# Two norms' per-token factors multiplied in behind the projections that read them, with the squares added on GpSimd and gates and values scaled per token

## The chip, the cores and the metric

The kernel runs on one NeuronCore of one Trainium2 chip. The metric is the device time in microseconds (us) of the whole program, the median of several executions. The engines are PE (TensorE, matrix multiply; PEld is its weight load), DVE (VectorE), ACT (ScalarE), POOL (GpSimd) and SP (SyncE, which only issues transfers). Each works through its own instructions in program order and waits on semaphores.

## The reference, cut to what matters

A decoder trunk of two layers over 256 tokens of width 1024, in float32: a gated linear recurrence with a dense SwiGLU, then a sparse attention with a mixture of eight experts. The change touches the dense SwiGLU and the projections for keys, values, queries and gates:

```python
def rmsnorm(x, g):
    y = xf * lax.rsqrt(jnp.mean(xf * xf, axis=-1, keepdims=True) + NORM_EPS)
    return (y * g.astype(jnp.float32)).astype(x.dtype)
def swiglu(x, w_gu, w_down):
    gate, up = jnp.split(x @ w_gu, 2, axis=-1)
    return (jax.nn.silu(gate) * up) @ w_down
...
    h = h + hgrn2_mixer(rmsnorm(h, norm_mix_g[0]), ...)     # ends in the projection "mixA"
    h = h + swiglu(rmsnorm(h, norm_ffn_g[0]), ffn_w_gu[0], ffn_w_down[0])
    kv = (rmsnorm(h, kv_norm_g) @ w_kv)                      # keys and values of three branches
    hn = rmsnorm(h, norm_mix_g[1])
    proj = hn @ b_w_in[0]       # queries, and sigmoid gates from its last 48 columns
    h = h + nsa_mixer(...)
    h = h + moe_swiglu(rmsnorm(h, norm_ffn_g[1]), ...)
```

The factor `rsqrt(mean(x*x) + eps)` is one number per token, so it may be multiplied in before a projection or behind it.

## The kernel before, in words

The residual `hT` stays in SBUF transposed: 8 tiles of 128 features by 256 tokens. A projection is a job of `project`: 256 output columns, that is 2 output tiles by 8 feature tiles. To hold float32 accuracy every operand is split in two rounded parts, `w_hi`/`w_lo` and `x_hi`/`x_lo`, and a job makes three sweeps of 16 matmuls of 128x256: high weights with `x_hi`, high weights with `x_lo`, low weights with `x_hi`. The first job after a norm (argument `wait_x`) waits tile pair by tile pair: for `x_hi` in the first sweep, for `x_lo` in the second.

Weights come by DMA from SP into a ring of six slots of 1 MB; ACT rounds a slot into one of three pairs (`make_hi`) and DVE makes the remainder (`make_lo`). A pair is refilled once its job is done: the end of job n lets ACT make the high part for job n+3, and DVE the low part. These refills stand at fixed places in the instruction streams of ACT and DVE, between the work on activations.

The order of jobs around the change is: `mixA` 0 to 3 (the recurrence's output projection), eleven rounds of `ga` (gate), `up` and, one round behind, `dn` (down), a small job `biasw`, then `kv0` 0 and 1, `k` 1, `v` 1, `k` 2, `v` 2 and `qB` 0 to 3. Between `mixA` and `ga` 0, and between the last `dn` and `kv0` 0, stands a norm:

- DVE adds the projection to `hT` (`residual`), ACT squares it into `xn`, PE sums the squares over the features with a matrix of ones (`norm_sum`, 8 float32 matmuls, 16 records), ACT makes `rstd` by Ln and Exp (`norm_stats`);
- DVE multiplies `hT`, the gain and `rstd` into `xn` (`normalise_input`), ACT rounds that into `x_hi` (`norm_hi`), DVE subtracts to get `x_lo`.

The order around it is written out by hand. ACT makes a weight refill (the high part for `ga` 1, and for `k` 1 at the second norm) behind its squares, and DVE makes that pair's low part behind the last residual addition. The queries take the second norm's factor with another gain: DVE makes that `xn` during the key projections, and `x_hi`/`x_lo` are made of it behind `v` 2. POOL has in this stretch two transfers that write and read back a bias table through DRAM, and eight that shift keys and values.

## Time and profile before

| | us |
|---|---|
| median of 3 runs | 1623.19 (1622.04 to 1623.97) |
| the profiled execution | 1627.96 |
| its span, first to last instruction | 1626.2 |
| PE busy | 1561.4 |
| DVE busy | 1195.7 |
| ACT busy | 1019.0 |
| POOL busy | 122.8 |

The stages by time from the span's start: recurrence up to 181.6, dense SwiGLU to 385.3, keys, values and queries to about 480, attention to about 597, and from there the mixture of experts. A busy PE is not a PE at its peak, since matmuls are pipelined; what counts here is when each job starts, and at which of its two levels (1.2 or 2.4 GHz, shown as 0.50 and 1.00) its clock was granted.

### The profile page before, as it was taken

Reading aid. Unit: us, or ns where it says so; the run is one execution under the profiler, and the core shown is the slowest. Engines: PE = TensorE matmul, PEld = TensorE weight load, DVE = VectorE, ACT = ScalarE, POOL = GpSimd, SP = SyncE. Lnnn points to the kernel's source line nnn. Section 1 sums busy time; section 2 is a strip of 40 time slices with the busy share of each in tenths; the row PEclk is TensorE's granted clock in tenths of the full one; section 3 lists DMA queues with packets and bytes.
Section 4 is the critical chain, followed back from the end, with each engine's and each line's share of the span. In section 5 each row is a group of like instructions: output and inputs, shape, how many; then the busy total and the mean of one; then the engine's idle time right before and its main releaser. Section 6 shows DMA issues by size and latency. Waiting matters only on the chain.

```text
span 1626.2 us, 23519 instructions
## 1 busy us (share of the span) xinstructions
PE 1561.4 (96%) x8964; PEld 1364.3 (84%) x8964; DVE 1195.7 (74%) x1050; ACT 1019.0 (63%) x993; POOL 122.8 (8%) x138
## 2 busy tenths in 40 slices
PE   8998899998998988999999999999999999999995
PEld 8997899997987778888888888888888888888884
DVE  6854454444544545888898898898898898898897
ACT  6743433334544654777777777777777777777774
POOL 0500000000111213400000000000000000001000
PEclk9999899999997999999999999999999999999998
DMA  9740355557972003999999999999999999999992
GB/s 303 243 157 1 106 175 188 182 181 148 246 224 89 1 1 144 376 380 336 391 376 339 390 376 341 373 382 351 383 379 342 387 370 347 384 372 348 409 374 97
DMA packets 174138, 446.98 MB, mean 275 GB/s; under 512 B 10915, under 2 KB 72572, under 8 KB 174082
## 3 DMA queue, kind: packets, MB, share of 16 engines
q1 hardware_dynamic: 169506, 430.00, 72.7%
q0 software_dynamic: 3680, 13.44, 3.8%
q10 hardware_dynamic: 896, 2.76, 0.4%
q8 instruction: 40, 0.66, 0.2%
q14 instruction: 16, 0.13, 0.0%
HBM read 433.32 MB, written 11.01 MB: 273 GB/s over the span
## 4 chain that ended last, share of the span: by engine, by line
PE 92%; DVE 2%; ACT 2%; issue 2%; DMA 1%; POOL 0%; ACTq 0%; POOLq 0%; DVEq 0%
PE ps L1609 89%; PE ps L1998 2%; ACT arena L1090 1%; DMA silu_g<-arena 0%; DVE xn L1250 0%; DVE arena L1417 0%; DVE arena L1420 0%; DMA arena<-item_rows,arena 0%; PE ps L1854 0%; DMA arena<-in_norm_mix_g 0%; ACT arena L1106 0%; PE ps L1620 0%; DVE arena L1399 0%; ACT x_hi L906 0%; ACT x_hi L922 0%
## 5 line engine op out<-in xcount | busy, mean ns | idle before, releaser
L552 DVE TENSOR_TENSOR w_lo<-ring,w_hi 128x2048 fp32r<-128x2048 f32 x339 | 774.2, 2291 | 123.9 <-ACT w_hi L548 123.0
L548 ACT ACTIVATE w_hi<-ring 128x2048 fp32r<-128x2048 f32 x339 | 650.9, 1920 | 258.2 <-PE ps L1609 256.4
L1609 PE MATMUL ps<-w_hi,x_hi 128*128 128x512 f32 (+1 forms) x1056 | 336.7, 383 | 2.7 <-DVE x_lo L1500 2.7
L1609 PE MATMUL ps<-w_hi,x_lo 128*128 128x512 f32 (+1 forms) x1056 | 333.9, 380 | 0.0
L1609 PE MATMUL ps<-w_lo,x_hi 128*128 128x512 f32 (+1 forms) x1056 | 284.1, 380 | 0.0
L501 DVE TENSOR_TENSOR w_lo<-ring,w_hi 128x2048 fp32r<-128x2048 f32 x67 | 153.2, 2292 | 135.6 <-ACT w_hi L495 135.5
L1609 PEld LDWEIGHTS ps<-w_hi,x_lo 128*128 128x128 f32 x1056 | 198.8, 188 | 37.5
L1609 PEld LDWEIGHTS ps<-w_lo,x_hi 128*128 128x128 f32 x1056 | 198.8, 188 | 37.5
L1609 PEld LDWEIGHTS ps<-w_hi,x_hi 128*128 128x128 f32 x1056 | 197.0, 188 | 38.3 <-issue 2.9
L1609 PE MATMUL ps<-w_hi,hid 128*128 128x512 f32 x768 | 191.5, 392 | 0.0
L495 ACT ACTIVATE w_hi<-ring 128x2048 fp32r<-128x2048 f32 x67 | 127.5, 1908 | 63.8 <-PE ps L1609 59.8
L1609 PEld LDWEIGHTS ps<-w_hi,hid 128*128 128x128 f32 x768 | 143.1, 188 | 28.9
L1609 PE MATMUL ps<-arena 128*128 128x128 f32 (+3 forms) x848 | 126.5, 297 | 15.2 <-ACT arena L1106 5.8
L1609 PEld LDWEIGHTS ps<-arena 128*128 128x128 f32 (+3 forms) x848 | 107.2, 188 | 34.4 <-issue 30.9
L1609 PE MATMUL ps<-x_hi,w_hi 128*128 128x256 f32 x800 | 114.7, 296 | 17.0 <-ACT x_hi L906 15.8
L1609 PEld LDWEIGHTS ps<-x_hi,w_hi 128*128 128x128 f32 x800 | 105.7, 200 | 23.3 <-issue 16.6
L1609 PE MATMUL ps<-x_lo,w_hi 128*128 128x256 f32 x800 | 106.9, 288 | 0.0
L1609 PE MATMUL ps<-x_hi,w_lo 128*128 128x256 f32 x800 | 104.4, 284 | 0.0
L1609 PE MATMUL ps<-w_lo,hid 128*128 128x512 f32 x384 | 102.9, 390 | 0.0
L1609 PEld LDWEIGHTS ps<-x_lo,w_hi 128*128 128x128 f32 x800 | 102.5, 197 | 0.0
L1609 PEld LDWEIGHTS ps<-x_hi,w_lo 128*128 128x128 f32 x800 | 99.7, 192 | 0.1
L1609 PEld LDWEIGHTS ps<-w_lo,hid 128*128 128x128 f32 x384 | 72.1, 188 | 15.1
(249 smaller groups left out, 1141.6 us busy)
## 6 DMA issues: line engine op xcount, KB each, us to landing
ring<-in_moe_w_gu SPq DMA_DIRECT2D x224, 1024.0 KB, 6.0
ring<-in_moe_w_down SPq DMA_DIRECT2D x112, 1024.0 KB, 5.9
ring<-in_ffn_w_gu SPq DMA_DIRECT2D x22, 1024.0 KB, 5.1
ring<-in_a_w_in SPq DMA_DIRECT2D x16, 1024.0 KB, 11.0
ring<-in_ffn_w_down SPq DMA_DIRECT2D x11, 1024.0 KB, 5.0
ring<-in_w_kv SPq DMA_DIRECT2D x6, 1024.0 KB, 5.0
ring<-in_a_w_out SPq DMA_DIRECT2D x4, 1024.0 KB, 5.2
ring<-in_b_w_in SPq DMA_DIRECT2D x4, 1024.0 KB, 5.3
```

The costliest lines, as they stand in the source:

```text
L495: eng.activation(w_hi[:, m, :], src, ACT.Copy).then_inc(hi_ready[m], 1)
L501: eng.tensor_tensor(w_lo[:, m, :], ring[:, RAW[name][0], :], w_hi[:, m, :].bitcast(F32), ALU.subtract).then_inc(lo_ready[m], 1)
L548: eng.activation(w_hi[:, m % PAIRS, :], ring[:, m % RING, :], ACT.Copy).then_inc(hi_ready[m % PAIRS], 1)
L552: eng.tensor_tensor(w_lo[:, m % PAIRS, :], ring[:, m % RING, :], w_hi[:, m % PAIRS, :].bitcast(F32), ALU.subtract).then_inc(lo_ready[m % P ...
L1090: act.activation(v, v, ACT.Exp, bias=RM[:, s, br:br + 1], accum_out=RS[:, s, br:br + 1]).then_inc(exp_done, 1)
L1609: return pe.matmul(o, w, x, start=start, stop=stop, **kw)
L1998: last = pe.transpose(ps[:, b, P * c:P * c + P], HM[:, at:at + P], ident)
```

## The change

The two norms no longer stand in front of the projections. ACT rounds `hT` times the gain straight into `x_hi` (`scaled_hi`, 8 activations of 128x256) once all of `mixA` (or of `dn`) has been computed, and DVE makes `x_lo` with one instruction for each tile (`scaled_lo`). The squares come behind that on ACT; POOL adds the eight tiles down to two (`add_squares`), and PE sums those two (`norm_sum`) behind `up` 0, or behind `kv0` 1. The factor is then multiplied in where results leave PSUM: by DVE for gate, up, compressed keys and values, keys and queries; by ACT with a scale per token for the values and the attention's gates, for which `norm_sum(2)` also computes the factor with the tokens along the partitions (4 more matmuls of one column). The gain of the gates' input is folded into `w_gate` on POOL, and the gates' projection reads `hT`.

```diff
+            def add_squares(s):
+                pool.wait_ge(squared, 4 * s)
+                pool.tensor_tensor(xn[:, 0:4, :], xn[:, 0:4, :], xn[:, 4:8, :], ALU.add).then_inc(pool_added, 1)
+                pool.wait_ge(pool_added, s)
+                pool.tensor_tensor(xn[:, 0:2, :], xn[:, 0:2, :], xn[:, 2:4, :], ALU.add).then_inc(squares_added, 1)
+
             evacuated(pool, ("mixA", 3))
             pool.dma_start(OH, ins["bias_onehot"]).then_inc(onehot_loaded, 16)
+            add_squares(1)
             pool.wait_ge(small_loaded, 16 * 7)
...
+            mix_gain = cols[:, ROW_MIX + KC:ROW_MIX + 2 * KC]
+            pool.tensor_tensor(w_gate[:, :, :], w_gate[:, :, :], mix_gain.unsqueeze(2).to_broadcast([P, KC, 3 * HB]), ALU.mult).then_inc(gate_folded, 1)
+            pool.wait_ge(gate_folded, 1)
...
-            def norm_stats(s, sources, meanwhile=lambda: None):
-
+            def scaled_hi(sources, gain):
+
+                filled(act, (sources, 3))
                 for b in range(4):
                     evacuated(act, (sources, b))
+                    for c in (2 * b, 2 * b + 1):
+                        last = act.activation(x_hi[:, T * c:T * c + T], hT[:, c, :], ACT.Copy, scale=cols[:, gain + c:gain + c + 1])
+                    last.then_inc(x_hi_ready, 1)
+
+            def square_all():
+                for b in range(4):
                     act.activation(xn[:, 2 * b:2 * b + 2, :], hT[:, 2 * b:2 * b + 2, :], ACT.Square).then_inc(squared, 1)
-                meanwhile()
+
+            def token_factors(s):
                 b = filled(act, ("sum", s))
+                if s == 2:
+                    act.activation(tok_scale, ps[:, b, T:T + TT], ACT.Ln, bias=eps[:, :], scale=1.0 / D)
                 act.activation(rstd[:, :], ps[:, b, 0:T], ACT.Ln, bias=eps[:, :], scale=1.0 / D).then_inc(bank_free[b], 1)
                 evacuated(act, ("sum", s))
+                if s == 2:
+                    act.activation(tok_scale, tok_scale, ACT.Exp, scale=-0.5)
                 act.activation(rstd[:, :], rstd[:, :], ACT.Exp, scale=-0.5).then_inc(rstd_ready, 1)
 
...
@@ -1002,16 +1025,20 @@
...
-            norm_stats(1, "mixA", lambda: refill_after(make_hi, act, ("mixA", 3)))
-            norm_hi(1)
-            act.preload_act_table_set("silu_and_others")
+            scaled_hi("mixA", ROW_FFN)
+            square_all()
+            refill_after(make_hi, act, ("mixA", 3))
             for j in range(FFN // 256):
-                k = filled(act, ("ga", j))
+                filled(act, ("ga", j))
+                refill(make_hi, act, ("ga", j))
+                if j == 0:
+                    token_factors(1)
+                    act.preload_act_table_set("silu_and_others")
                 if j >= 2:
-                    evacuated(act, ("up", j - 2))
-                act.activation(SG[:, j % 2, :], ps[:, k, :], ACT.Silu).then_inc(bank_free[k], 1)
-                refill(make_hi, act, ("ga", j))
-                evacuated(act, ("up", j))
+                    act.wait_ge(hidden_made, j - 1)
+                evacuated(act, ("ga", j))
+                act.activation(SG[:, j % 2, :], gate_scaled[:, j % 2, :], ACT.Silu).then_inc(silu_done, 1)
+                act.wait_ge(hidden_made, j + 1)
                 if j >= 2:
                     halves_used(act, ("dn", j - 2))
                 act.activation(hid[:, j % 2, 0, :], HF[:, j % 2, :], ACT.Copy).then_inc(hid_hi, 1)
...
-            norm_stats(2, "down", lambda: refill_after(make_hi, act, ("dn", FFN // 256 - 1)))
-            norm_hi(2)
-
+            scaled_hi("down", ROW_KV)
+            square_all()
+            refill_after(make_hi, act, ("dn", FFN // 256 - 1))
 
             for b in range(2):
-                k = filled(act, ("kv0", b))
-                act.activation(raw0[:, 2 * b:2 * b + 2, :], ps[:, k, :].rearrange("p (j t) -> p j t", j=2), ACT.Copy).then_inc(bank_free[k], 1)
                 refill(make_hi, act, ("kv0", b))
+            token_factors(2)
             for br in (1, 2):
-                k = filled(act, ("k", br))
-                act.activation(ksq[br - 1], ps[:, k, :].rearrange("p (j t) -> p j t", j=2), ACT.Square).then_inc(sq_b, 1)
+                evacuated(act, ("k", br))
+                act.activation(ksq[br - 1], key_scaled[:, br - 1, :, :], ACT.Square).then_inc(sq_b, 1)
                 refill(make_hi, act, ("k", br))
                 k = filled(act, ("v", br))
-                act.activation(VB[:, br - 1, :, :], ps[:, k, :].rearrange("p (a n) -> p a n", a=TT), ACT.Copy).then_inc(bank_free[k], 1)
+                if br == 1:
+                    act.wait_ge(rstd_ready, 2)
+                for tt in range(TT):
+                    last = act.activation(VB[:, br - 1, tt, :], ps[:, k, 256 * tt:256 * tt + 256], ACT.Copy, scale=tok_scale[:, tt:tt + 1])
+                last.then_inc(bank_free[k], 1)
                 if br == 2:
-                    norm_hi(3)
+                    scaled_hi("down", ROW_MIX + KC)
                 refill(make_hi, act, ("v", br))
                 k = filled(act, ("ksum", br))
...
-                k = filled(act, ("qB", b))
+                evacuated(act, ("qB", b))
                 if b >= 2:
-                    evacuated(act, ("k", b - 1))
-                v = ps[:, k, :].rearrange("p (c t) -> p c t", c=2)
-                act.activation(QT[:, 2 * b:2 * b + 2, :], v, ACT.Copy)
-                act.activation(qsq[:, 2 * b:2 * b + 2, :], v, ACT.Square).then_inc(bank_free[k], 1)
+                    act.wait_ge(keys_scaled, b - 1)
+                act.activation(qsq[:, 2 * b:2 * b + 2, :], QT[:, 2 * b:2 * b + 2, :], ACT.Square).then_inc(query_squared, 1)
...
-            def normalise(s, dst, gain, ready):
-                dve.wait_ge(rstd_ready, s)
-                for c in range(KC):
-                    dve.scalar_tensor_tensor(dst[:, c, :], hT[:, c, :], cols[:, gain + c:gain + c + 1], rstd[:, :],
-                                             ALU.mult, ALU.mult).then_inc(ready, 1)
-
...
-            def normalise_input(s, gain):
-
-                dve.wait_ge(rstd_ready, s)
-                for b in range(5):
-                    if b < 4:
-                        for c in (2 * b, 2 * b + 1):
-                            dve.scalar_tensor_tensor(xn[:, c, :], hT[:, c, :], cols[:, gain + c:gain + c + 1], rstd[:, :],
-                                                     ALU.mult, ALU.mult).then_inc(xn_ready, 1)
-                    if b >= 1:
-                        x_lo_of((slice(512 * b - 512, 512 * b), xn[:, 2 * b - 2:2 * b, :].rearrange("p c t -> p (c t)")))
+            def scaled_lo(gain):
+
+                for b in range(4):
+                    x_pieces[0] += 1
+                    dve.wait_ge(x_hi_ready, x_pieces[0])
+                    for c in (2 * b, 2 * b + 1):
+                        last = dve.scalar_tensor_tensor(x_lo[:, T * c:T * c + T], hT[:, c, :], cols[:, gain + c:gain + c + 1],
+                                                        x_hi[:, T * c:T * c + T].bitcast(F32), ALU.mult, ALU.subtract)
+                    last.then_inc(x_lo_ready, 1)
+
+            per_token = rstd[:, :].unsqueeze(1).to_broadcast([P, 2, T])
+
+            def by_token(bank):
+                return ps[:, bank, :].rearrange("p (m t) -> p m t", m=2)
...
             residual("mixA")
-            normalise_input(1, ROW_FFN)
+            scaled_lo(ROW_FFN)
             for j in range(FFN // 256):
+                k = filled(dve, ("ga", j))
+                dve.wait_ge(rstd_ready, 1)
+                if j >= 2:
+                    dve.wait_ge(silu_done, j - 1)
+                dve.tensor_tensor(gate_scaled[:, j % 2, :].rearrange("p (m t) -> p m t", m=2), by_token(k), per_token, ALU.mult).then_inc(bank_free[k], 1)
                 refill(make_lo, dve, ("ga", j))
-                evacuated(dve, ("ga", j))
+                k = filled(dve, ("up", j))
+                dve.tensor_tensor(up_scaled[:, j % 2, :].rearrange("p (m t) -> p m t", m=2), by_token(k), per_token, ALU.mult).then_inc(bank_free[k], 1)
+                evacuated(dve, ("up", j))
                 if j >= 2:
                     dve.wait_ge(hid_hi, j - 1)
-                k = filled(dve, ("up", j))
-                dve.tensor_tensor(HF[:, j % 2, :], SG[:, j % 2, :], ps[:, k, :], ALU.mult).then_inc(bank_free[k], 1)
-                evacuated(dve, ("up", j))
+                dve.wait_ge(silu_done, j + 1)
+                dve.tensor_tensor(HF[:, j % 2, :], SG[:, j % 2, :], up_scaled[:, j % 2, :], ALU.mult).then_inc(hidden_made, 1)
+                dve.wait_ge(hidden_made, j + 1)
                 dve.wait_ge(hid_hi, j + 1)
                 dve.tensor_tensor(hid[:, j % 2, 1, :], HF[:, j % 2, :], hid[:, j % 2, 0, :].bitcast(F32), ALU.subtract).then_inc(hid_lo, 1)
                 refill(make_lo, dve, ("up", j))
...
-            normalise_input(2, ROW_KV)
-            dve.wait_ge(x_lo_ready, x_pieces[0])
+            scaled_lo(ROW_KV)
             for b in range(2):
                 refill(make_lo, dve, ("kv0", b))
-
-            normalise(2, xn, ROW_MIX + KC, xn_ready)
+                dve.wait_ge(rstd_ready, 2)
+                k = filled(dve, ("kv0", b))
+                dve.tensor_tensor(raw0[:, 2 * b:2 * b + 2, :], by_token(k), per_token, ALU.mult).then_inc(bank_free[k], 1)
+            dve.tensor_scalar(tok_minus, tok_scale, -1.0, None, ALU.mult)
             for br in (1, 2):
+                k = filled(dve, ("k", br))
+                dve.tensor_tensor(key_scaled[:, br - 1, :, :], by_token(k), per_token, ALU.mult).then_inc(bank_free[k], 1)
+                evacuated(dve, ("k", br))
                 refill(make_lo, dve, ("k", br))
                 if br == 2:
                     filled(dve, ("v", 2))
-                    input_lo(xn)
+                    scaled_lo(ROW_MIX + KC)
                 refill(make_lo, dve, ("v", br))
 
...
+                last.then_inc(keys_scaled, 1)
+            def query_scaled(b):
+                k = filled(dve, ("qB", b))
+                dve.tensor_tensor(QT[:, 2 * b:2 * b + 2, :], by_token(k), per_token, ALU.mult).then_inc(bank_free[k], 1)
+
+            query_scaled(0)
             refill(make_lo, dve, ("qB", 0))
-
             for s in range(2):
-                dve.wait_ge(shifted, 16 * 4 * (s + 1) if s == 1 else 16 * 8)
+                dve.wait_ge(shifted, 16 * 8)
...
+                query_scaled(s + 1)
+            query_scaled(3)
...
             def norm_sum(s):
                 b = free_bank(pe, ("sum", s))
-                for c in range(KC):
-                    if c % 2 == 0:
-                        pe.wait_ge(squared, 4 * (s - 1) + c // 2 + 1)
-                    last = mm(ps[:, b, 0:T], ones, xn[:, c, :], c == 0, c == KC - 1)
+                pe.wait_ge(squares_added, s)
+                for c in range(2):
+                    last = mm(ps[:, b, 0:T], ones, xn[:, c, :], c == 0, c == 1)
+                if s == 2:
+                    for tt in range(TT):
+                        for c in range(2):
+                            last = mm(ps[:, b, T + tt:T + tt + 1], xn[:, c, P * tt:P * tt + P], ones[:, 0:1], c == 0, c == 1)
                 last.then_inc(bank_full[b], 1)
...
-            norm_sum(1)
...
-            for n in range(4):
-                free_bank(pe, ("down", n))
             for j in range(FFN // 256 + 1):
                 if j < FFN // 256:
                     project(("ga", j), j == 0)
                     project(("up", j), False)
+                if j == 0:
+                    norm_sum(1)
+                if j == 1:
+                    for n in range(4):
+                        free_bank(pe, ("down", n))
                 if j:
...
             mm(ps[0:HB, b, :], tb[:, :], OH[:, 0:2 * T], True, True).then_inc(bank_full[b], 1)
-            norm_sum(2)
             project(("kv0", 0), True)
             project(("kv0", 1), False)
+            norm_sum(2)
             for br in (1, 2):
...
+            pe.wait_ge(gate_folded, 1)
             b = free_bank(pe, ("gate",))
             for tt in range(TT):
                 for k in range(KC):
-                    last = mm(ps[:, b, 48 * tt:48 * tt + 48], xn[:, k, P * tt:P * tt + P], w_gate[:, k, :], k == 0, k == KC - 1)
+                    last = mm(ps[:, b, 48 * tt:48 * tt + 48], hT[:, k, P * tt:P * tt + P], w_gate[:, k, :], k == 0, k == KC - 1)
```

The first place is ACT between `mixA` and the dense SwiGLU. In the program before: the three refills of weights, the squares (`xn<-hT`), the refill for `ga` 1, `rstd`, and `x_hi` from the normed `xn`.

```order
L495 ACTIVATE w_hi<-ring 128x2048 [waits bank_full6,slot_ready3]
L897 ACTIVATE xn<-hT 128x512 [waits bank_free4]
L897 ACTIVATE xn<-hT 128x512 [waits bank_free5]
L897 ACTIVATE xn<-hT 128x512 [waits bank_free6]
L897 ACTIVATE xn<-hT 128x512 [waits bank_free7]
L495 ACTIVATE w_hi<-ring 128x2048 [waits bank_full7,slot_ready4]
L900 ACTIVATE rstd<-ps,eps 128x256 [waits bank_full0]
L902 ACTIVATE rstd<-rstd 128x256 [waits bank_free0]
L906 ACTIVATE x_hi<-xn 128x512 [waits xn_ready] x4
```

And in the changed program, at the same place on ACT:

```order
L500 ACTIVATE w_hi<-ring 128x2048 [waits bank_full6,slot_ready3]
L915 ACTIVATE x_hi<-hT,cols 128x256 [waits bank_free4,bank_full7]
L915 ACTIVATE x_hi<-hT,cols 128x256
L915 ACTIVATE x_hi<-hT,cols 128x256 [waits bank_free5]
L915 ACTIVATE x_hi<-hT,cols 128x256
L915 ACTIVATE x_hi<-hT,cols 128x256 [waits bank_free6]
L915 ACTIVATE x_hi<-hT,cols 128x256
L915 ACTIVATE x_hi<-hT,cols 128x256 [waits bank_free7]
L915 ACTIVATE x_hi<-hT,cols 128x256
L920 ACTIVATE xn<-hT 128x512 x4
L500 ACTIVATE w_hi<-ring 128x2048 [waits bank_full7,slot_ready4]
L500 ACTIVATE w_hi<-ring 128x2048 [waits bank_full0,slot_ready5]
```

The eight roundings moved ahead of the squares, and the refill for `ga` 1 (the row with slot_ready4) now stands behind both; the same order stands at the second norm.

The second place is DVE at the same point of the program, from the last residual addition (`hT<-hT,ps`) on. Before:

```order
L1340 TENSOR_TENSOR hT<-hT,ps 128x512 [waits bank_full7]
L501 TENSOR_TENSOR w_lo<-ring,w_hi 128x2048 [waits hi_ready1]
L1250 SCALAR_TENSOR_TENSOR xn<-hT,cols,rstd 128x256 [waits bank_free7,bank_free6,rstd_ready,bank_free5,bank_free4]
L1250 SCALAR_TENSOR_TENSOR xn<-hT,cols,rstd 128x256 x3
L1236 TENSOR_TENSOR x_lo<-xn,x_hi 128x512 [waits x_hi_ready]
```

In the changed program, on DVE:

```order
L1368 TENSOR_TENSOR hT<-hT,ps 128x512 [waits bank_full7]
L506 TENSOR_TENSOR w_lo<-ring,w_hi 128x2048 [waits hi_ready1]
L1274 SCALAR_TENSOR_TENSOR x_lo<-hT,cols,x_hi 128x256 [waits bank_free7,bank_free6,x_hi_ready,bank_free5,bank_free4]
L1274 SCALAR_TENSOR_TENSOR x_lo<-hT,cols,x_hi 128x256
L1274 SCALAR_TENSOR_TENSOR x_lo<-hT,cols,x_hi 128x256 [waits x_hi_ready]
```

The normed `xn` is gone and `x_lo` is made straight from `hT`, but the low part of the weights for `ga` 1 (`w_lo`, waiting for hi_ready1) stands ahead of it, as it stood ahead of `xn`.

## Rows read from the trace of the kernel before

**Rows 1.** The page's busy time by engine, and its chain's shares by engine.

```profile
PE 1561.4 (96%) x8964; PEld 1364.3 (84%) x8964; DVE 1195.7 (74%) x1050; ACT 1019.0 (63%) x993; POOL 122.8 (8%) x138
...
PE 92%; DVE 2%; ACT 2%; issue 2%; DMA 1%; POOL 0%; ACTq 0%; POOLq 0%; DVEq 0%
```

**Rows 2.** Chain of waits at the first norm: start us, us, what.

```profile
186.99 1.67 DVE xn L1250 x4
...
192.16 17.95 PE ps L1609 x126
```

**Rows 3.** Chain of waits at the second norm.

```profile
388.98 1.90 ACT w_hi L495
...
391.01 2.29 DVE w_lo L501
...
398.38 11.69 PE ps L1609 x79
```

**Rows 4.** Timeline at the first norm: start us, us, engine line, instruction, idle before.

```profile
181.40 3.62 PE L1609 MATMUL ps<-xn,const 128*128 128x256 f32 x16
181.59 0.69 DVE L1340 TENSOR_TENSOR hT<-hT,ps 128x512 f32<-128x512 f32 x1 [1.46 <-PE ps L1609]
...
184.78 2.29 DVE L501 TENSOR_TENSOR w_lo<-ring,w_hi 128x2048 fp32r<-128x2048 f32 x1 [2.50 <-ACT w_hi L495]
...
188.67 1.50 PE L1609 MATMUL ps<-x_hi,w_hi 128*128 128x256 f32 x4 [3.66 <-ACT x_hi L906]
...
199.87 2.08 PE L1609 MATMUL ps<-x_hi,w_hi 128*128 128x256 f32 x16
...
205.63 2.08 PE L1609 MATMUL ps<-x_hi,w_hi 128*128 128x256 f32 x16
```

**Rows 5.** Timeline at the second norm.

```profile
386.65 2.43 ACT L897 ACTIVATE xn<-hT 128x512 f32<-128x512 f32 x4 [4.75 <-DVE hT L1340]
...
405.47 2.08 PE L1609 MATMUL ps<-x_hi,w_hi 128*128 128x256 f32 x16
```

**Rows 6.** PE by stretches of 1 us: length, PE busy, PEclk, DMA share, GB/s.

```profile
187.00:188.00 1.00, 0.00 (x0) 0.91 0.00 0
...
198.00:199.00 1.00, 1.00 (x10) 0.97 0.00 0
...
402.00:403.00 1.00, 1.00 (x7) 0.57 1.14 115
```

**Rows 7.** Groups of instructions up to 480 us: shapes, count | busy us, mean ns | idle.

```profile
L922 ACT ACTIVATE x_hi<-ps,cols 128x256 fp32r<-128x256 f32 x8 | 3.0, 486 | 0.0
...
L1060 ACT ACTIVATE silu_g<-silu_g 128x512 f32<-128x512 f32 x4 | 2.2, 618 | 0.0
...
L1220 DVE SCALAR_TENSOR_TENSOR x_lo<-ps,cols,x_hi 128x256 fp32r<-128x256 f32 x8 | 3.2, 477 | 1.1 <-ACT x_hi L922 1.1
```

**Rows 8.** Timeline in the recurrence: POOL beside DVE.

```profile
52.72 2.29 DVE L501 TENSOR_TENSOR w_lo<-ring,w_hi 128x2048 fp32r<-128x2048 f32 x1
...
52.94 3.22 POOL L730 TENSOR_TENSOR arena<-arena 128x512 f32<-128x512 f32 x1 [2.02 <-ACT arena L948]
...
69.87 1.30 POOL L732 TENSOR_TENSOR arena<-arena 128x512 f32<-128x512 f32 x1
```

**Rows 9.** Timeline of PE in the router's projection.

```profile
616.58 1.85 PE L1609 MATMUL ps<-w_router,hT 128*128 128x8 f32 x16
```

**Rows 10.** Timeline between the last values and the first queries.

```profile
435.32 0.60 ACT L1035 ACTIVATE arena<-ps 128x512 f32<-128x512 f32 x1 [3.36 <-PE ps L1609]
435.81 2.18 ACT L906 ACTIVATE x_hi<-xn 128x512 fp32r<-128x512 f32 x4
...
439.33 2.08 PE L1609 MATMUL ps<-x_lo,w_hi 128*128 128x256 f32 x16
```

**Rows 11.** Timeline of POOL and DVE: the transfers behind the bias table, and their reader.

```profile
422.20 1.20 POOL L757 DMA_DIRECT2D arena<-bias_rows  x1 [34.40 <-DMA bias_rows<-arena]
...
448.50 3.94 DVE L1399 TENSOR_TENSOR arena<-arena,cols 128x240 f32<-128x240 f32 x8
```

26 lines of the change are left out of this document (14 added, 12 removed).

## The prediction

> **What bounds the kernel now.** The page comes first: PE is busy for 96% of the span, and it holds 92% of the chain that ended last [rows 1]. DVE and ACT are far from full. So work moved among DVE, ACT and POOL is worth only what it does to the times at which PE may start, and to PE's own instruction count. The chain of waits over the two norms shows where PE is not the chain: DVE's `xn` starts at 186.99 us, behind the sum of squares and ACT's `rstd`, and PE runs without a gap only from 192.16 us [rows 2]. At the second norm the chain goes through a weight refill, the high part at 388.98 and the low part at 391.01 us, and PE's unbroken work begins at 398.38 us [rows 3]. The timeline gives the fixed points between which I compare. `mixA` is done at 181.59 us, when DVE starts its last addition, and `up` 0 starts at 205.63 us; `ga` 0 ends at 199.87 us [rows 4]. At the second norm the first evacuated tile is squared from 386.65 us, and `kv0` 0 ends at 405.47 us [rows 5]. Last, the granted clock: PE is at its upper level up to 187 us, has been idle since 185.02 [rows 4], falls, and is back at the upper level only at 198 us; at the second norm it is back late in the second that begins at 402 us [rows 6].
>
> **Prices.** A job of 48 matmuls takes 205.63 - 199.87 = 5.76 us at the upper level, 0.12 us for each matmul [rows 4]. Eight scaled roundings of 128x256 on ACT take 3.0 us, four squares of 128x512 take 2.2 us (the group of the same shape from SBUF), eight remainders of 128x256 on DVE 3.2 us, and an operation of two tensors of 128x512, one in PSUM, 0.69 us [rows 4, 7]. A weight refill is 1.90 us on ACT and 2.29 us on DVE [rows 3]. The price of the lower clock level is read off too. From 192.16 us PE had 42 matmuls of `ga` 0 left (10 of the first sweep, two full sweeps), 5.04 us at 0.12; it ended at 199.87, so the level cost 2.67 us [rows 2, 4]. From 398.38 us the same 42 ended at 405.47: 2.05 us [rows 3, 5]. The mean is 2.36 us.
>
> **First norm.** The change lets ACT round `x_hi` at 181.6 us, so PE starts near 182.5 and not at 188.67 [rows 4]. But the first sweep is all that this sets free. The second sweep reads `x_lo`, and on DVE `x_lo` stands behind the low part for `ga` 1, which waits for its high part, which on ACT now stands behind the eight roundings and the four squares. Worked out: 181.6 + 3.0 (`x_hi`) + 2.2 (squares) + 1.9 (high part) + 2.3 (low part) + 3.2 (`x_lo`) = 194.2 us. PE has its first sweep done by 186 (last `x_hi` at 184.6, then ten matmuls) and idles until the first `x_lo` at 191.8, six us against 3.66 before [rows 4]. So its clock falls again, as it did in the gap behind 185.02 [rows 6]. At 194.2 there remain 10 + 16 matmuls, 3.1 us, and I add the same 2.36 us for the clock: `ga` 0 ends at 199.7 against 199.87, a gain of 0.2 us. Then PE must still add the squares, which stood inside the gap before and now stand behind `up` 0: 4 records of the 16 that took 3.62 us, 0.9 us [rows 4]. Sum of the first norm: +0.7 us.
>
> **Second norm.** The same chain starts at 386.65 us: + 3.0 + 2.2 + 1.9 + 2.3 + 3.2 = 399.3 us for the last `x_lo`, against 398.38 for the last `x_hi` before. With 26 matmuls left instead of 42: 399.3 + 3.1 + 2.36 = 404.7 against 405.47, a gain of 0.7 us. Behind `kv0` 1 PE then adds the squares, 0.9 us, and eight records for the factors along the partitions, which I take at the router's 1.85 / 16 = 0.115 us each [rows 9]: 0.9 us. Sum: +1.1 us.
>
> **Between values and queries.** ACT evacuated `v` 2 in one instruction of 0.60 us and rounded `x_hi` in 2.18 us, and PE was held by `x_hi` until its second sweep at 439.33 [rows 10]. Now the values take two scaled copies of 128x256 (0.75 us at the rate of the eight in [rows 7]) and the rounding 3.0 us. The last `x_hi` comes at 435.32 + 0.75 + 3.0 = 439.1, and with ten matmuls behind it the second sweep starts at 440.3. `x_lo`, one pair behind, ends at 439.9. +1.0 us.
>
> **What is hidden.** In each round of the SwiGLU, DVE gets two more products of 0.69 us; it had three refills and two small ones, 8.3 of 17.3 us, so they are covered. The first round is tight: from the end of PE's sum, Ln and Exp (1.0), gate product (0.7), low part for `up` 1 (2.3), up product (0.7), hidden product (0.7), ACT's rounding (0.6), high part for `dn` 0 (1.9) and its low part (2.3) end 10.3 us later, and PE wants `dn` 0 after two jobs, 11.5 us. The cover is 1.2 us; without it PE waits by what is missing. POOL's additions (1024 and 512 elements) cost 1.30 to 3.22 us for each 512 [rows 8], 3.9 to 9.7 us in all, from 186.8; PE asks for them at about 205. At the second norm they run from 391.9 to at most 401.6, and PE asks at 410. The two added transfers' neighbours do not move: the shifted keys still wait for the bias table until 422.20, and their reader starts at 448.50 [rows 11]; DVE's query products and ACT's squares of them keep up with PE's job of 5.76 us. The attention's gates get a second short activation beside PE's next matmuls. These count as zero, at most 0.3 us in all; they cannot gain.
>
> **A rule weighed.** DVE's refill took 2.29 us while POOL was in a product of two tensors, the same as elsewhere; it was POOL that went from 1.30 to 3.22 us [rows 8]. The Trainium skill, GPSIMD Engine Reference, Key points, says that GpSimd shares its SBUF interfaces with VectorE and contends with DVE instructions that have two SBUF inputs, which is what the refill and the `x_lo` instructions are. By that rule DVE could be the one that loses; this trace agrees that there is contention and shows POOL paying for it.
>
> **Sum.** 0.7 + 1.1 + 1.0 = +2.8 us on the profiled execution: 1627.96 becomes 1630.8. The timed runs have a median 4.77 us lower, 1623.19, so the forecast is 1626.0 us. A measurement of this kernel can tell 0.2% from no change, 3.2 us: below 1619.9 is faster, above 1626.4 slower. The forecast lies within, near the upper edge. Bounds: if the lower clock level costs nothing at either norm, 4.7 us less, 1621.3; if it costs 2.67 us at both and the hidden parts 0.3, 1626.9.
>
> **The rivals.**
> 1. The early `x_hi` carries through: `x_lo` follows it and PE runs on. The first norm would end at 186 + 3.84 = 189.8 against 199.87, the second at 394.8 against 405.47. That is -20.7 us, with the added sums +1.8 and the queries +1.0: 1605. For it speaks that PE's wait of 3.66 us at the first norm was for ACT's `x_hi` [rows 4]; against it the order of DVE's instructions, which no timing can change. 4%.
> 2. Half of that: the squares or the refill are much shorter than their rows, or the clock does not fall in the gap. With no price for the clock and 2 us less of chain at each norm: 1617. 8%.
> 3. Slower, by the clock between values and queries. PE kept its upper level there, with gaps of 0.43 us and a paced first sweep. Now it idles about 0.9 us and has two matmuls for each 0.75 us over 3 us. If the level falls there, the queries pay 2.05 to 2.67 us: 1628.4. 15%.
> 4. Slower, by the first round: the factor comes so late that `dn` 0 waits, from the point where the 10.3 us exceed 11.5. Each us beyond costs one; with 2 us it is 1628. 7%.
> 5. Slower, by DVE losing to POOL: if the refill and the `x_lo` of each norm ran at half rate beside the additions, 5.5 us at each, 1637. Against it the row of 2.29 us. 3%.
> 6. The change does nothing on PE's path (the gains and added sums cancel exactly and the queries' x_hi is hidden): 1623 to 1625; this lies inside my forecast's spread.
>
> **How the numbers follow.** The forecast with its spread of the clock's price (1621.3 to 1626.9) has 63%, and a third of it lies above 1626.4. Slower: a third of 63%, and the rivals 3 to 5 nearly whole, 25%, less what low clock prices take back, 5%: 41%. Faster: rivals 1 and 2 with 12%, and 1% of unforeseen: 13%. Within 0.2%: 46%. The range reaches down to halfway to rival 2 and up over rivals 3 and 4 together: 1619.0 to 1630.5 us.
>
> **What would show it.** In the changed profile the first sweep of `ga` 0 starts near 182.5 us, and the second waits for DVE's `x_lo` until about 191.8; the chain there reads squares, `w_hi`, `w_lo`, `x_lo`. `ga` 0 ends near 199.7 and `kv0` 0, counted from the last `dn`, 0.7 us sooner than before. PE's sums of squares are 4 and 12 records. The queries' second sweep starts 1 us later after `v` 2. The forecast is wrong if PE never waits for `x_lo` (rival 1), if PEclk stays at 1.00 in the gap (rival 2) or falls behind `v` 2 (rival 3), if PE waits ahead of `dn` 0 (rival 4), or if DVE's refill takes more than 2.3 us beside POOL (rival 5).

## The result, and the profile after

The changed kernel takes 1627.77 us (median of 8 runs, 1626.81 to 1630.95), the kernel before 1623.14 us on the same chip (median of 8, 1619.58 to 1625.48). The ratio is 1.0034, with a 95% interval of 1.0023 to 1.0045: slower by 4.6 us. The forecast was 1626.0 us, +2.8, inside the 0.2% that counts as the same. The time lies in its range of 1619.0 to 1630.5, but above 1626.4, from where the prediction called it slower (41%, against 46% for no change).

The page of the changed kernel, first line and the chain's shares by engine:

```profile
PE 1556.7 (96%) x8948; PEld 1357.5 (83%) x8948; DVE 1211.8 (75%) x1069; ACT 1019.7 (63%) x1004; POOL 131.5 (8%) x143
...
PE 93%; ACT 3%; DVE 2%; issue 1%; DMA 1%; POOL 0%; ACTq 0%; SPq 0%; POOLq 0%; DVEq 0%
```

Against [rows 1] PE has 16 records fewer, and is still the bound; the difference of 0.3% has to be looked for where PE isn't the chain. The chain of waits at the first norm, start us, us, what:

```profile
184.08 0.76 ACT x_hi L915 x2
...
184.90 2.48 ACT x_hi L915 x6
187.38 2.08 ACT xn L920 x4
189.46 1.81 ACT w_hi L500
...
191.29 0.06 DVE w_lo L506
...
193.97 3.29 DVE x_lo L1274 x4
```

It is the chain that the prediction wrote down, link by link: roundings, squares, high part, low part, `x_lo`. (Most of the refill's own time stands in this view as issue behind the short `w_lo` row.) It replaces the one in [rows 2], which went through the sum, the factor and `xn`. The timeline of the same stretch shows its lengths (start us, us, engine line, instruction, idle before):

```profile
189.55 2.34 POOL L750 TENSOR_TENSOR xn<-xn 128x1024 f32<-128x1024 f32 x1 [3.67 <-ACT xn L920]
191.29 2.75 DVE L506 TENSOR_TENSOR w_lo<-ring,w_hi 128x2048 fp32r<-128x2048 f32 x1 [6.52 <-ACT w_hi L500]
191.97 3.19 POOL L752 TENSOR_TENSOR xn<-xn 128x512 f32<-128x512 f32 x1
193.97 4.86 DVE L1274 SCALAR_TENSOR_TENSOR x_lo<-hT,cols,x_hi 128x256 fp32r<-128x256 f32 x8
...
195.93 0.80 PE L1653 MATMUL ps<-x_lo,w_hi 128*128 128x256 f32 x2 [6.30 <-DVE x_lo L1274]
...
203.23 2.08 PE L1653 MATMUL ps<-x_hi,w_hi 128*128 128x256 f32 x16
...
208.99 1.03 PE L1653 MATMUL ps<-xn,const 128*128 128x256 f32 x4
```

PE waits 6.30 us for `x_lo` where it waited 3.66 for `x_hi` [rows 4]. Two durations are not those of the prediction: the refill took 2.75 us, not 2.29, and the eight `x_lo` 4.86, not 3.2. Both run beside POOL, which adds squares and then multiplies gains into `w_router` and `w_gate` (0.47 and 0.89 us). The refill came 0.60 us before POOL's first addition ended (189.55 + 2.34); POOL's second addition came during the refill, took 3.19 us and ended 1.12 us behind it, inside `x_lo`.

The second norm has the same form. Its timeline:

```profile
398.24 2.64 DVE L506 TENSOR_TENSOR w_lo<-ring,w_hi 128x2048 fp32r<-128x2048 f32 x1 [5.61 <-ACT w_hi L500]
400.81 4.25 DVE L1274 SCALAR_TENSOR_TENSOR x_lo<-hT,cols,x_hi 128x256 fp32r<-128x256 f32 x8
...
402.74 4.88 PE L1653 MATMUL ps<-x_lo,w_hi 128*128 128x256 f32 x16 [5.95 <-DVE x_lo L1274]
...
410.33 2.08 PE L1653 MATMUL ps<-x_hi,w_hi 128*128 128x256 f32 x16
...
416.09 1.03 PE L1653 MATMUL ps<-xn,const 128*128 128x256 f32 x4
416.96 0.95 PE L1653 MATMUL ps<-const,xn 128*128 128x1 f32 x8
417.77 2.16 PE L1653 MATMUL ps<-x_hi,w_hi 128*128 128x256 f32 x16
```

Beside POOL's additions the refill takes 2.64 us and `x_lo` 4.25. The two products stand only at the first norm.

PE's granted clock by stretches of 1 us at the first norm (length, PE busy, PEld, DVE, ACT, POOL, clock, DMA share, GB/s):

```profile
185.00:186.00 1.00, 0.64 (x3) 0.46 (x4) 0.00 (x0) 1.00 (x3) 0.80 (x1) 1.00 1.04 430
186.00:187.00 1.00, 0.70 (x4) 0.43 (x4) 0.00 (x0) 1.00 (x4) 0.00 (x0) 1.00 0.99 402
187.00:188.00 1.00, 0.70 (x6) 0.57 (x5) 0.00 (x0) 1.00 (x3) 0.00 (x0) 0.92 0.16 59
188.00:189.00 1.00, 1.00 (x6) 1.00 (x6) 0.00 (x0) 1.00 (x3) 0.00 (x0) 0.50 0.00 0
...
201.00:202.00 1.00, 1.00 (x8) 1.00 (x8) 0.00 (x0) 0.00 (x0) 0.00 (x0) 0.76 0.00 0
```

The clock is at its lower level (0.50, 1.2 GHz) before the long gap begins: it falls at about 187.8 us, late in the first sweep, which the pieces of `x_hi` pace (PE 0.64 to 0.70 busy in the 3 us from 185). The prediction let it fall in the gap. It is back at about 201.5 us (0.76 in the last row), when PE has worked through the `x_lo` sweep.

Last, the queries. ACT's two value copies, its roundings, and PE:

```profile
441.93 0.84 ACT L1064 ACTIVATE arena<-ps,arena 128x256 f32<-128x256 f32 x2 [2.60 <-PE ps L1653]
442.66 3.29 ACT L915 ACTIVATE x_hi<-hT,cols 128x256 fp32r<-128x256 f32 x8
...
441.73 1.02 PE L1653 MATMUL ps<-silu_g,const 128*128 128x512 f32 x2
...
446.00 1.46 PE L1653 MATMUL ps<-x_hi,w_hi 128*128 128x256 f32 x10 [0.29 <-ACT x_hi L915]
447.30 2.08 PE L1653 MATMUL ps<-x_lo,w_hi 128*128 128x256 f32 x16
```

### The profile page after: what moved, and what is told of

It reads as the page before. It is cut to its first block, busy times and chain, and to the rows that moved or that the text cites. A ratio compares the mean times of both kernels' runs of the same rounds, so it can differ in the third digit from the quotient of the medians.

```text
span 1625.7 us, 23539 instructions
## 1 busy us (share of the span) xinstructions
PE 1556.7 (96%) x8948; PEld 1357.5 (83%) x8948; DVE 1211.8 (75%) x1069; ACT 1019.7 (63%) x1004; POOL 131.5 (8%) x143
## 4 chain that ended last, share of the span: by engine, by line
PE 93%; ACT 3%; DVE 2%; issue 1%; DMA 1%; POOL 0%; ACTq 0%; SPq 0%; POOLq 0%; DVEq 0%
PE ps L1653 91%; PE ps L2048 2%; ACT x_hi L915 1%; ACT arena L1120 1%; DMA ring<-in_a_w_in 0%; DVE arena L1461 0%; DVE arena L1464 0%; PE ps L1903 0%; ACT w_hi L500 0%; DMA arena<-item_rows,arena 0%; DVE x_lo L1274 0%; ACT arena L1136 0%; ACT xn L920 0%; ACT x_hi L945 0%; DVE w_lo L506 0%
## 5 line engine op out<-in xcount | busy, mean ns | idle before, releaser
L1653 PE MATMUL ps<-x_lo,w_hi 128*128 128x256 f32 x800 | 110.7, 292 | 12.8 <-DVE x_lo L1274 12.8
```

The lines of the kernel that those rows point to most:

```text
L1653: return pe.matmul(o, w, x, start=start, stop=stop, **kw)
```

## The experiments

Where does the time go? I cut the stretch that the change touches at instructions which both kernels have: the last sweep of `mixA` 3 (M), the two matmuls of `arena,tb` behind the SwiGLU (B), the eight 128x512 matmuls on `silu_g` behind the query jobs (Q) and the first attention scores (S). A trace gives one execution, and what the clock does at the norms differs between executions, so each kernel was traced once more by these two runs.

**The kernel before, again.** 

> The kernel before unaltered, for a second profile. Theory (the start and the attention differ from one execution to the next by the granted clock and the transfers): mixA ends within 3 us of 181.6, the stretch from there to ga 0's end is again 18.3 us within 1 us, and the gates' projection takes either 3.7 or 6.7 us. Rival (the changed kernel's attention is faster by itself): 6.7 us here again.

**The changed kernel, again.** 

> The changed kernel unaltered, for a second profile. Theory (its profiled span of 1625.7 us was a lucky one: the end of the queries came 8.0 us later than in the kernel before, and the attention gave 6.3 us back because the granted clock did not fall behind the key copies): in another profile the time up to the end of the queries is again some 8 us later or 5 us with an equal start, and the attention gives back a different amount. Rival (the attention is really faster in the changed kernel): the gates' projection again takes 3.7 us and not 6.7.

They took 1623.11 and 1628.42 us. Each ratio below is to the kernel before on that run's own chip; a difference in us between two edits can cross chips, on which the median of the kernel before was 1622.97 to 1623.57. The stretches, in us, from the starts of those rows (the last two lines are read in the same way from the experiments below):

```
                         M to B    B to Q    Q to S    M to S
before                   204.81     76.17     19.80    300.78
before, again            203.53     77.29     19.40    300.22
changed                  206.53     79.93     18.01    304.47
changed, again           207.69     80.58     18.09    306.36
changed, POOL late       205.10     79.50     18.22    302.82
changed, x_lo first      197.36     70.78     17.91    286.05
```

By the means of each pair the change costs 2.9 us around the first norm, 3.5 around the second norm and the queries, and gives back 1.55 behind the queries: +4.9 us, against 4.6 measured. Two executions of one kernel differ by up to 1.3 us in a stretch: `ga` 0 ended 20.40 and 19.12 us behind M in the kernel before, 21.26 and 22.44 in the changed one. So the stage differences are good to about 1 us, and small terms are not to be read from a single pair. In the second execution of the changed kernel the clock also fell between values and queries (1.00 to 0.50 at 444.5 us, and the ten matmuls took 2.38 us instead of 1.46); it didn't in the first.

What lies behind S explains the profiled execution of the kernel before, which stood 4.8 us above its median. From S to the end the four traces take 1146.0 (before), 1139.8 (before, again), 1139.3 and 1140.4 us (changed). The attention's gate projection, in the kernel before and in the kernel before, again:

```profile
481.19 6.73 PE L1609 MATMUL ps<-w_gate,xn 128*128 128x48 f32 x32
```

```profile
482.50 3.67 PE L1609 MATMUL ps<-w_gate,xn 128*128 128x48 f32 x32
```

In the first the clock fell at 481.4 us, just behind S, where PE had waited 1.97 us for the key copies; in the second, after a wait of 1.56 us, it stayed up until 490.6. So the changed kernel's attention is not faster than that of the kernel before at its median. But all eight traces with the changed code show 3.67 us, and two of the three with the kernel before's order (the third is an experiment below) show 6.73 and 6.90. Whether the change makes that slow start of the attention rarer, by its shorter wait there, is not shown.

**POOL adds after x_lo.** Theory A: DVE and POOL, working beside each other, delay each other by whole instructions, and this lengthens refill and `x_lo`. The edit makes POOL wait:

```
             def add_squares(s):
                 pool.wait_ge(squared, 4 * s)
+                pool.wait_ge(x_lo_ready, 4 + 4 * (s + 1))
```

> The changed kernel with one wait more: POOL begins to add the squares only when DVE has made all of x_lo. Theory (DVE and POOL take turns by whole instructions, and the one that comes second waits for the other's running instruction): DVE's low part for ga 1 takes 2.3 us and not 2.75, for k 1 2.3 and not 2.64, the eight x_lo instructions 3.3 us and not 4.86 and 4.25. PE's second sweeps start and end 1 to 2 us sooner at each norm; POOL's 1024-element addition stays at 2.3 us and the 512-element one falls from 3.19 to about 1.3. Time 2.5 to 3.5 us less than the changed kernel: 1624 to 1625. Rival (these DVE instructions are slow by themselves, since hT and x_hi both lie in SBUF): they keep 4.2 to 4.9 us and the time stays at 1627.8.

Measured: 1624.51 us (12 runs, 1622.09 to 1632.48), ratio to before 1.0009 (0.9992 to 1.0026), 3.3 us below the changed kernel. The timeline at the first norm:

```profile
189.06 2.29 DVE L506 TENSOR_TENSOR w_lo<-ring,w_hi 128x2048 fp32r<-128x2048 f32 x1 [6.52 <-ACT w_hi L500]
191.27 3.25 DVE L1275 SCALAR_TENSOR_TENSOR x_lo<-hT,cols,x_hi 128x256 fp32r<-128x256 f32 x8
...
192.20 4.88 PE L1654 MATMUL ps<-x_lo,w_hi 128*128 128x256 f32 x16 [4.49 <-DVE x_lo L1275]
...
197.11 1.27 POOL L753 TENSOR_TENSOR xn<-xn 128x512 f32<-128x512 f32 x1
```

Both DVE durations are back at the values that the prediction used, and POOL's second addition takes 1.27 us instead of 3.19. PE's wait shrinks by 1.81 us. At the second norm the durations are back at 2.29 and 3.24 us too. Only POOL's work was moved, the products with the additions, so the collision with POOL is shown to cost about 3 us of the 4.6. The size is rough, since the intervals of the two ratios just touch (up to 1.0026, from 1.0023); the DVE time that the two norms lose in the changed kernel's trace, 2.07 and 1.35 us, agrees with it.

**Four more additions on POOL.** How do they collide: by turns, or by sharing a rate?

```
+                for n in range(4):
+                    pool.wait_ge(pool_again, 4 * (s - 1) + n + 1)
+                    pool.tensor_tensor(xn[:, 6:8, :], xn[:, 6:8, :], xn[:, 4:6, :], ALU.add)...
```

> The changed kernel with four more additions of 128x512 on GpSimd behind each of the two pairs of sums of squares (their results are used by nothing); what waits for the sums waits for these too. Theory of turns (whichever of DVE and GpSimd comes second waits for the end of the other's instruction and then runs at its own speed): each of the additions, 1.27 us alone, stretches to 1.6 to 1.7 us by one x_lo of 0.41 us ahead of it, and each makes one x_lo instruction wait 1.27 us: the eight x_lo, 3.25 us alone and 4.3 to 4.9 in the changed kernel, take up to 8.3 us, most of them in two groups (0.41 us, and 1.6 to 1.7 us), with 3 to 5 in the long group. The time is 4 to 8 us over the changed kernel's, 1632 to 1636 us. Rival (the two share a bandwidth, and both run slower in proportion while they overlap): all x_lo that overlap take the same time between 0.5 and 1.0 us, none takes 1.6. Rival 2 (no contention, only the longer wait for the sums): x_lo is as in the changed kernel, and the sums of squares of the first norm come later.

Measured: 1638.95 us (4 runs, 1633.27 to 1641.07), ratio 1.0091 (1.0069 to 1.0113). One view groups the eight `x_lo` (durations min/median/max in ns; first and last start in us, so from 194.0 to 202.9); the timeline has POOL's four beside them:

```profile
L1277 DVE SCALAR_TENSOR_TENSOR x_lo<-hT,cols,x_hi x8: 471/1477/1487, 194.0 to 202.4; 128x256 fp32r<-128x256 f32 x8
```

```profile
195.30 5.54 POOL L755 TENSOR_TENSOR xn<-xn 128x512 f32<-128x512 f32 x4
```

One by one the eight take 1.48 (five of them), 0.51, 1.04 and 0.47 us. The five long ones are each as long as one addition of 1.33 us and 0.15, the one of 1.04 as long as the product of 0.89 and 0.15, and the last, with nothing of POOL beside it, is at 0.47. That is waiting for whole instructions; no sharing of a rate takes an instruction of 0.47 us to 1.48 beside one of 1.33. I had the details wrong: POOL's additions are 1.33 us and hardly stretched, a round of both is 1.40 us and not 1.7, and with that more `x_lo` are hit (8.90 us in all, where 8.3 was the upper end) and the time is 11.2 us up by the medians (9.3 by the ratios), not 4 to 8. So DVE, coming second, waits for the end of POOL's instruction. But a round of 1.40 us is less than the 1.27 of an addition alone and the 0.40 from one `x_lo` to the next alone: part of each instruction runs beside the other, and which part is not shown here. A chain of short DVE instructions loses about 1 us, a little less than its length, for each addition that it meets.

**High part ahead of the squares.** The squares stand in the chain without being needed by it:

```
             scaled_hi("mixA", ROW_FFN)
-            square_all()
             refill_after(make_hi, act, ("mixA", 3))
+            square_all()
```

(and the same at the second norm.)

> The changed kernel with one move at each of the first two norms: on ACT, the high part of the next pair of weights (1.81 us) is made ahead of the eight squares (2.08 us) instead of behind them. Theory (the chain is x_hi, squares, high part, low part, x_lo, and the squares as well as GpSimd's sums are only in its way): the low part starts 2.1 us earlier at each norm, and GpSimd's sums, now 2.1 us later by the low part's start, run into the x_lo pieces instead of into the low part, for about the same loss of 1.6 to 2.1 us. The first sweeps end 2 us earlier at each norm: 4 us in all, 1623.8 against 1627.8 us, ratio 1.0004; up to 6 us if TensorE's clock doesn't fall. Rival (the sums of squares set the first round, since the factors are needed for the first gate): the matmuls that sum the squares wait for GpSimd, PE gains under 1 us at each norm, the time is 1626 or more.

Measured: 1627.33 us (12 runs, 1623.24 to 1631.42), ratio 1.0023 (1.0013 to 1.0032). The expectation of 1623.8 was wrong, and theory A says why:

```profile
189.14 2.29 DVE L506 TENSOR_TENSOR w_lo<-ring,w_hi 128x2048 fp32r<-128x2048 f32 x1 [4.45 <-ACT w_hi L500]
...
191.27 2.35 POOL L750 TENSOR_TENSOR xn<-xn 128x1024 f32<-128x1024 f32 x1 [5.47 <-ACT xn L920]
191.34 6.95 DVE L1274 SCALAR_TENSOR_TENSOR x_lo<-hT,cols,x_hi 128x256 fp32r<-128x256 f32 x8
```

The chain did get 2.1 us shorter up to `x_lo`. But all of POOL's work now falls into `x_lo`, which loses 6.95 - 3.25 = 3.70 us there, where refill and `x_lo` together lost 0.46 + 1.61 = 2.07 in the changed kernel. I had assumed the loss unchanged. Of the 2.1 us saved on ACT, 1.6 are given back on DVE.

**Values later.** At the queries, branch 2's value copies go behind the roundings:

```
+                if br == 2:
+                    scaled_hi("down", ROW_MIX + KC)
                 for tt in range(TT):
                     last = act.activation(VB[:, br - 1, tt, :], ...
                 last.then_inc(bank_free[k], 1)
-                if br == 2:
-                    scaled_hi("down", ROW_MIX + KC)
```

> The changed kernel with one move: on ACT, the two scaled value copies of branch 2 (0.84 us) stand behind the roundings of the queries' x_hi instead of ahead of them. Theory (the third place is set by the chain value copies, x_hi, and costs what stands ahead of x_hi on ACT): the second sweep of the first query job, which starts 1.37 us later than before in the changed kernel, comes back by about 0.8 us, to +0.5; the time falls by 0.8, to about 1627.0 us against 1627.8, ratio to the kernel before 1.0028. Rival (the third place costs by the value bank being free later or by the slower roundings from SBUF, 3.3 against 3.0 us): the sweep stays where it is or moves by under 0.3 us, and the time stays at 1627.8.

Measured: 1625.57 us (12 runs, 1624.83 to 1627.52), ratio 1.0011 (1.0001 to 1.0021). PE and ACT in that place:

```profile
439.98 3.31 ACT L915 ACTIVATE x_hi<-hT,cols 128x256 fp32r<-128x256 f32 x8 [2.60 <-PE ps L1653]
...
439.78 1.02 PE L1653 MATMUL ps<-silu_g,const 128*128 128x512 f32 x2
...
443.33 1.45 PE L1653 MATMUL ps<-x_hi,w_hi 128*128 128x256 f32 x10 [0.30 <-ACT x_hi L915]
```

From the row of `silu_g` to the ten matmuls it is 3.55 us against 4.27 before the edit: -0.72, the expected 0.8. The median fell by 2.2 us. The rest would fit a clock that falls here less often, now that PE waits 0.7 us less. Of the six kept traces with the values first it fell in two (the changed kernel, again, and POOL late, at 441.0 us), and the stretch to Q was 1.5 us longer in both; in the two with the values later it didn't fall. That is 0.5 us in the mean, too few traces to show it, and the rest of the 2.2 stays open.

**x_lo before the refill.** The strongest test of the chain as the prediction wrote it: rival 1 there failed by DVE's order alone. The edit takes the refill for `ga` 1 out of the residual and puts it behind `x_lo`, and at the second norm puts the one for `k` 1, which stood just ahead of `x_lo`, behind it:

```
-                    if (name, b) in PAIR:
+                    if (name, b) in PAIR and (name, b) != ("mixA", 3):
                         refill(make_lo, dve, (name, b))
...
             scaled_lo(ROW_FFN)
+            refill(make_lo, dve, ("mixA", 3))
```

> The changed kernel with DVE's order altered at two places: the low part of the weights for ga 1 and for k 1 is made behind x_lo and not ahead of it. Theory (PE idles in front of its second sweep only because x_lo stands behind that refill): PE's waits of 6.30 and 5.95 us for x_lo vanish, ga 0 ends some 8.4 us sooner (42 matmuls from the last x_hi on, 5.0 us, and about 2.4 us for the lower clock level), kv0 0 some 8.7 us sooner: 1627.8 - 17.1 = 1610.7, if nothing in the first rounds takes the wait over. x_lo takes 3.3 us since POOL is not adding yet. Rival (the factor or the squares come next: POOL's sum or the first round's chain stalls PE, or PE is held by x_hi at the lower clock level): a gain under 8 us, 1620 or more, with a new wait of PE behind up 0 or ahead of dn 0.

Measured: 1608.33 us (6 runs, 1605.60 to 1609.26), ratio 0.9895 (0.9872 to 0.9919). DVE, POOL and PE at the first norm:

```profile
183.47 3.26 DVE L1274 SCALAR_TENSOR_TENSOR x_lo<-hT,cols,x_hi 128x256 fp32r<-128x256 f32 x8 [0.35 <-ACT x_hi L915]
...
189.64 2.78 DVE L506 TENSOR_TENSOR w_lo<-ring,w_hi 128x2048 fp32r<-128x2048 f32 x1 [2.92 <-ACT w_hi L500]
...
190.35 3.23 POOL L752 TENSOR_TENSOR xn<-xn 128x512 f32<-128x512 f32 x1
...
187.83 2.81 PE L1654 MATMUL ps<-x_lo,w_hi 128*128 128x256 f32 x16
```

`x_lo` follows `x_hi` by one pair, PE goes from the first sweep into the second without a wait, and `ga` 0 ends 12.09 us behind M instead of 21.26. The same collision with POOL is still there (2.78 and 3.23 us), now under PE's work, where PE doesn't wait for it. This is the order that rival 1 had in mind, and the time is near its 1605.

**The same move in the kernel before.** Is the gain the order's alone?

```
             normalise_input(1, ROW_FFN)
+            refill(make_lo, dve, ("mixA", 3))
```

(with the same removal in the residual, and the same order at the second norm.)

> The kernel before with the move that took the changed kernel from 1627.8 to 1608.3 us: on DVE, the low part of the next pair of weights is made behind the x_lo of both norms instead of ahead of it. Theory (the move pays only where x_lo can be made from the sum of the residual and the gains, without the tokens' factors): in the kernel before DVE makes that low part while it waits for the factors, so behind x_lo it takes away nothing from the path; the low part is then needed by the first sweep behind x_lo, starts 2.3 us later than x_lo ends at the earliest and PE has 2 sweeps of about 2 us to run first, so the time is 1623 to 1624 us, ratio 1.000 to 1.002. Rival (the order on DVE by itself was the fault, whatever the factors do): the time falls by 5 us or more, below 1618.6.

Measured: 1624.54 us (10 runs, 1619.32 to 1629.02), ratio 1.0008 (0.9989 to 1.0027): no gain that can be told from none. In the kernel before DVE made most of that low part, from 184.78 us [rows 4], while it waited for the factor. It did delay `xn` a little: ACT's factor was done at 185.98 and `xn` started at 186.99; with the move PE's first sweep starts 0.9 us sooner behind M, and `ga` 0 ends after 18.55 us instead of 20.40 and 19.12. From M to S the trace takes 299.5 us against 300.8 and 300.2, within what two executions differ by. So the two edits are worth +4.6 and +1.6 us (the second not told from zero) one by one, and -15 together.

**All that helped, and the sweep's order.** With values later, and in the first job behind a norm the input pieces in the outer loop:

```
-                    for m in range(2):
-                        for c in range(KC):
+                    pairs = [(m, c) for c in range(KC) for m in range(2)] if wait_x else [(m, c) for m in range(2) for c in range(KC)]
+                    for m, c in pairs:
```

> The kernel with the low part of the weights behind x_lo on DVE at both norms (it took 1608.3 us), with two more moves: the value copies of branch 2 behind the roundings of the queries' x_hi on ACT, and the first job's sweeps behind a norm taken by input pieces in the outer loop and output halves in the inner one, so that 4 of the 16 matmuls follow the last piece of x_hi or x_lo instead of 10. Theory (the sweeps now are paced by the pieces): each sweep that waits for pieces ends up to 6 half-size matmuls of 0.13 us, 0.8 us, earlier; where the sweep of x_hi ends earlier, PE waits longer for x_lo instead, so the gain counts once or twice: 1 to 3 us in all, with the 0.8 of the value copies, 1605 to 1607 us, ratio 0.988. Rival (PE is no longer waiting at these places, so the order in a sweep is worth nothing): 1607.5 to 1608.3.

Measured: 1603.39 us (5 runs, 1598.85 to 1604.68), ratio 0.9872 (0.9856 to 0.9888): 1.3% faster than the kernel before, and a little under the expected 1605. PE and its clock at the first norm:

```profile
182.40 3.04 PE L1654 MATMUL ps<-x_hi,w_hi 128*128 128x256 f32 x16 [1.09 <-ACT x_hi L915]
185.27 2.08 PE L1654 MATMUL ps<-x_lo,w_hi 128*128 128x256 f32 x16
```

```profile
186.00:187.00 1.00, 1.00 (x11) 1.00 (x10) 0.00 (x0) 1.00 (x3) 0.18 (x1) 1.00 0.08 16
```

The clock of the kernel without this order (the one above), in a stretch of 2 us:

```profile
186.00:188.00 2.00, 2.00 (x11) 2.00 (x11) 0.72 (x2) 2.00 (x5) 0.10 (x1) 0.52 0.00 0
```

The second row is to be read with the start of the sweep, 183.48 us there and 182.40 here. The paced sweep lasts 2.87 us (182.40 to 185.27) instead of 4.35, and the clock stays at its upper level where it was 0.52; in all other traces with the changed code it fell in this sweep, at 185.0 to 187.9 us. `ga` 0 ends 9.88 us behind M; 2.2 us of that are the sweep's order and the clock that it keeps. At the second norm the clock still falls (0.50 at 379 us), but PE doesn't wait for `x_lo` there either.

## Why the prediction was right or wrong

The form was right at all three places: what the chain consists of, that the early `x_hi` wouldn't carry through, and that the sums of squares and the queries add time. The sizes were too small by about 2 us in sum, as follows. That the range held the time is partly luck: 1627.77 is above the forecast's own spread of 1621.3 to 1626.9, in the part that the range had for rivals 3 and 4. What filled it was a step of the forecast itself, the low part at 2.3 us and `x_lo` at 3.2, and the sign that was named for rival 5, a refill of more than 2.3 us beside POOL.

- **First norm, predicted +0.7.** In the first pair of traces, with M at the same point (the changed one runs 2.50 us later there), `ga` 0 ends at 200.73 against 199.87: +0.9, not -0.2. The step that failed is the refill at 2.3 and `x_lo` at 3.2 us: they took 2.75 and 4.86, 2.1 us more, and the roundings 3.30 instead of 3.0. The last `x_lo` came 2.1 us later than the sum had it. In this trace the clock took back half of that: 26 matmuls in 200.73 - 196.33 = 4.40 us are 1.3 us over 3.1, not 2.36; in the second trace it took back nothing (5.58 us, 2.5 over 3.1). The added sum is 0.68 us (from 208.99 to the next job's start at 209.67), not 0.9. The end of the norm is so +1.5, and M to B has +1.7. In the mean of both pairs `ga` 0 ends 2.1 us later and M to B has +2.9: the forecast's +0.7 and the 2.1 us that refill and `x_lo` took more.
- **Second norm, predicted +1.1.** From the matmuls of `arena,tb` on, `kv0` 0 ended after 21.83 and 21.00 us in the changed kernel and after 21.19 and 22.32 before: -0.3 in the mean, where -0.7 was forecast. Here too refill and `x_lo` lost 0.35 and 1.0 us. The sums took 1.68 us, 1.8 predicted. Together +1.3 to +1.4: nearly right, by two errors that partly balance. `kv0` 0 ended 1.0 us later than the sum had it (21.4 against 20.4 behind `arena,tb`), and the one execution of the kernel before that the sum was set against was 0.6 us quicker there than the mean of two.
- **Between values and queries, predicted +1.0.** From the row of `silu_g` the second sweep comes 5.57 us later instead of 4.21: +1.36. Here the term of the roundings was mis-sized, 3.29 us from SBUF where the row that I took, 3.0 us, read PSUM [rows 7]; the two copies took 0.84 instead of 0.75. Rival 3, the clock falling here, was no rival but an occasional cost: in one of the two executions, 0.9 us on the ten matmuls and 1.5 us in all.
- **What was hidden.** The first round held: `dn` 0 didn't wait. But the prediction's 3.9 to 9.7 us of POOL's additions, counted as zero, looked only at who waits for POOL. They ran beside DVE's chain, and there they cost 3 us (POOL late: -3.3 us). The rule weighed in the prediction was the right one: the Trainium skill, GPSIMD Engine Reference, Key points, warns of exactly this pair of engines, and this case's refill at 2.75 against 2.29 us agrees. The row of 2.29 us beside POOL [rows 8] didn't speak against it: there DVE had started at 52.72 and POOL at 52.94, so POOL was the second and paid. Here POOL's addition was running when the refill came. Rival 5 had the mechanism with 3% and a price of 5.5 us at each norm; the price is 2.1 and 1.35 us of DVE's time, so the rival had the right cause at too high a price, and the forecast's own refill and `x_lo` had the price of DVE alone.
- **Not foreseen: 1.6 us given back.** Behind the queries PE waits for key copies, which POOL makes by DMA and closes with a memset. The kernel before, again, and then the changed kernel:

```profile
479.50 1.80 POOL L781 MEMSET arena<- 64x2048 f32 x1 [5.18 <-DMA silu_g<-arena]
...
481.56 1.10 PE L1609 MATMUL ps<-arena 128*128 128x256 f32 x4 [1.56 <-POOL arena L781]
```

```profile
484.38 1.80 POOL L797 MEMSET arena<- 64x2048 f32 x1 [3.82 <-DMA silu_g<-arena]
...
486.44 1.10 PE L1653 MATMUL ps<-arena 128*128 128x256 f32 x4 [0.18 <-issue]
```

  POOL waits 1.3 to 1.8 us less for the copies, though they are issued at the same distance from Q (7.96 us in the first execution of both). All runs with the changed code show it; why the copies land sooner wasn't tried and stays open.
- **Sum.** 2.94 + 3.53 - 1.55 = 4.9 us by the traces, 4.6 by the clocked runs, 2.8 predicted. The miss of 1.8 us is two larger ones of opposite sign, 3.3 for the collision and 1.6 given back behind the queries. That the time stood above 1626.4 follows from the collision alone: without it the kernel is at 1624.5.

## What to carry to other kernels

When an operation is moved to an idle engine, ask not only who waits for it but what the neighbours do at that minute: a duration taken from one overlap holds only for the same order of arrival. When a value becomes available earlier, follow every engine's program order up to its last reader; here one refill in front of `x_lo` turned 15 us of gain into 4.6 us of loss, and moving it gained nothing that could be measured until the value was early.
